# A decoder block with 32 routed experts in fp32 on one core: expert blocks of up to 32 tokens computed in four column tiles, and a weight ring with two places for the first four chunks

## What was changed

A block whose expert has at most 32 tokens left runs "narrow": its first product puts the four groups of output columns into four 32-wide column tiles of one PSUM bank, and its second product splits the contraction over two further tiles. Other blocks stay in two 64-wide tiles, in another order of the four products and another grouping of the columns. The one-hot matrices of a narrow block name each token twice, so that the parts are summed when the block is added. TensorE picks the form by branches at run time. The weight ring is laid out by the parity of the expert: chunks 0 to 3 have two places each, chunks 4 to 11 one place each, and the order of the loads is as before. A load of chunks 4 to 11 now waits for the same chunk of the expert before.

```diff
-    SPAN = RING + EXTRA
-    TURN = next(n for n in range(1, NE) if PER_E * n % SPAN == 0)
-    assert PER_E == RING and MOE0 % RING == 0 and NE % TURN == 0
+    NARROW = SLOTS // 2
+    assert PER_E == RING and MOE0 % RING == 0 and NE % 2 == 0 and EXTRA == PER_E - KD
...
-        SC = [psum("SC0"), psum("SC1")]
+        HH = ctx.enter_context(nc.psum_tensor("SC", [P, 2, 512], F32))
+        SC = [HH[:, 0, :], HH[:, 1, :]]
...
-        def slot_of(e, ch):
-
-            return (PER_E * e + ch) % SPAN
+        def slot_of(odd, ch):
+
+            return ch + (RING if odd and ch < EXTRA else 0)
+
+        def arrival(odd, ch):
+
+            return arrived_odd[ch] if odd and ch < EXTRA else arrived[ch]
...
-            def later_chunks(e, e_mod, chunks, after):
-
-
+            def later_chunks(e, odd, second):
 
                 prev = sp.value_load(blk_t[0:1, bass.ds(e, 1)], min_val=1, max_val=NBLK * NE)
                 earlier = sp.value_load(early_t[0:1, bass.ds(e, 1)], min_val=0, max_val=NBLK * NE)
-                for ch in chunks:
-                    old = ch + PER_E * (after + 1) - SPAN
-                    if old == KD - 1:
+                for ch in range(EXTRA, PER_E):
+                    if ch == KD - 1:
                         sp.wait_ge(h_psum, prev)
-                    elif old == PER_E - 1:
+                    elif ch == PER_E - 1:
                         sp.wait_ge(y_psum, prev)
                     else:
-                        sp.wait_ge(ring_free, earlier * (PER_E - 2) + (old if old >= KD else old + 1))
-                    expert_chunk(e + after, e_mod + after, ch)
-
-            with sp.Fori(0, NE // TURN - 1) as turn:
-                for j in range(1, TURN + 1):
-                    later_chunks(turn * TURN + j, j, range(EXTRA, PER_E), 0)
-                    later_chunks(turn * TURN + j, j, range(EXTRA), 1)
-
-            for e in range(NE - TURN + 1, NE):
-                later_chunks(e, e % TURN, range(EXTRA, PER_E), 0)
-                if e < NE - 1:
-                    later_chunks(e, e % TURN, range(EXTRA), 1)
+                        sp.wait_ge(ring_free, earlier * (PER_E - 2) + (ch if ch >= KD else ch + 1))
+                    expert_chunk(e, odd, ch)
+
+                if second:
+                    for ch in range(EXTRA):
+                        expert_chunk(e + 1, 1 - odd, ch)
+
+            with sp.Fori(0, NE // 2 - 1) as pair:
+                for j in range(2):
+                    later_chunks(pair * 2 + (j + 1), 1 - j, True)
+            later_chunks(NE - 1, 1, False)
...
-            def bias():
-
-                for q, bank in enumerate((HG, HL)):
-                    for half in range(2):
-                        last = mm(bank[64 * half:64 * half + 64, :], sel_e[:, :],
-                                  b1all[:, q * D + half * HD:q * D + (half + 1) * HD],
-                                  start=True, stop=False, tile_position=(0, 64 * half), skip_group_check=True)
-                last.then_inc(biased, 1)
+            def quarter(rows, q):
+
+                return rows.rearrange("p (g q n) -> p g q n", g=2, q=4)[:, :, q, :]
+
+            def hidden(wide, lhs, rows, **flags):
+
+                for q in range(4):
+                    if wide:
+                        half, j = divmod(q, 2)
+                        out_, at = HH[64 * half:64 * half + 64, j, :], (0, 64 * half)
+                    else:
+                        out_, at = HH[32 * q:32 * q + 32, 0, :], (0, 32 * q)
+                    last = mm(out_.rearrange("p (g n) -> p g n", g=2), lhs[:, 0:SLOTS if wide else NARROW],
+                              quarter(rows, q), tile_position=at, skip_group_check=True, **flags)
+                return last
+
+            def bias(wide):
+                hidden(wide, sel_e, b1all, start=True, stop=False).then_inc(biased, 1)
...
+            cnt0 = pe.value_load(cnt_t[0:1, 0:1], min_val=1, max_val=T)
+            with pe.If(cnt0 > NARROW):
+                bias(True)
+            with pe.Else():
+                bias(False)
...
-            def expert_block(turn, e_mod, num):
-
+            def expert_block(pair, odd, num, cnt, b):
+
+                after = pe.value_load(next_t[0:1, bass.ds(b * NE + (pair * 2 + odd), 1)], min_val=1, max_val=NBLK * NE - 1)
+                next_hot = pe.value_load(hot_t[0:1, bass.ds(after, 1)], min_val=0, max_val=2 * NBLK - 1)
                 pe.wait_ge(xgT_scaled, num)
 
                 def chunk_arrived(ch):
 
-                    seen = (e_mod // 2 + 1) * 16 + (0 if e_mod % 2 else per_slot[ch])
-                    pe.wait_ge((arrived, arrived_odd)[e_mod % 2][ch], turn * (TURN // 2 * 16) + seen)
+                    if ch < EXTRA:
+                        pe.wait_ge(arrival(odd, ch), pair * 16 + (16 + (0 if odd else per_slot[ch])))
+                    else:
+                        pe.wait_ge(arrival(odd, ch), pair * 32 + (16 * (odd + 1) + per_slot[ch]))
 
                 def weights(ch, lo, hi):
-                    return ring[:, slot_of(e_mod, ch), lo:hi]
-
-                for k in range(KD):
-
-                    chunk_arrived(k)
-                    for q, bank in enumerate((HG, HL)):
+                    return ring[:, slot_of(odd, ch), lo:hi]
+
+                def first_product(wide):
+                    for k in range(KD):
+                        chunk_arrived(k)
+                        lhs = xgT[:, k % 4, k // 4, :]
+                        last = hidden(wide, lhs, weights(k, 0, 2 * D), start=False, stop=(k == KD - 1))
+                        last.then_inc(h_psum if k == KD - 1 else ring_free, 1)
+
+                def second_product(wide):
+                    for k in range(KD):
+                        ch = KD + k // 2
+                        if k % 2 == 0:
+
+                            chunk_arrived(ch)
                         for half in range(2):
-                            last = mm(bank[64 * half:64 * half + 64, :], xgT[:, k % 4, k // 4, :],
-                                      weights(k, q * D + half * HD, q * D + (half + 1) * HD),
-                                      start=False, stop=(k == KD - 1), tile_position=(0, 64 * half),
-                                      skip_group_check=True)
-                    if k == KD - 1:
-                        last.then_inc(h_psum, 1)
-                    else:
-                        last.then_inc(ring_free, 1)
+                            if wide:
+                                r0, n, lhs = 64 * half, SLOTS, actT[:, k % 4, k // 4, :]
+                                first, final = k == 0, k == KD - 1
+                            else:
+
+                                r0, n = 64 * half + 32 * (k % 2), NARROW
+                                lhs = actT.rearrange("p m h s -> p m (h s)")[:, k % 2, (k // 2) * NARROW:(k // 2 + 1) * NARROW]
+                                first, final = k < 2, k >= KD - 2
+                            last = mm(YB[r0:r0 + n, :], lhs,
+                                      weights(ch, (k % 2) * D + half * HD, (k % 2) * D + (half + 1) * HD),
+                                      start=first, stop=final, tile_position=(0, r0), skip_group_check=True)
+                        if k == KD - 1:
+                            last.then_inc(y_psum, 1)
+                        elif k % 2 == 1:
+                            last.then_inc(ring_free, 1)
+
+                with pe.If(cnt > b * SLOTS + NARROW):
+                    first_product(True)
+                with pe.Else():
+                    first_product(False)
...
-                bias()
+                with pe.If(next_hot < NBLK):
+                    bias(True)
+                with pe.Else():
+                    bias(False)
...
+                with pe.If(cnt > b * SLOTS + NARROW):
+                    second_product(True)
+                with pe.Else():
+                    second_product(False)
+
+            with pe.Fori(0, NE // 2) as pair:
+                for j in range(2):
+                    cnt = pe.value_load(cnt_t[0:1, bass.ds(pair * 2 + j, 1)], min_val=1, max_val=T)
+                    before = pe.value_load(blk_t[0:1, bass.ds(pair * 2 + j, 1)], min_val=0, max_val=NBLK * NE)
                     with pe.Fori(0, NBLK) as b:
                         with pe.If(cnt > b * SLOTS):
-                            expert_block(turn, j, pe.snap(before + (b + 1)))
+                            expert_block(pair, j, pe.snap(before + (b + 1)), cnt, b)
...
                 here = dve.snap(b * NE + e)
-                after = dve.value_load(next_t[0:1, 0, bass.ds(here, 1)], min_val=0, max_val=NE)
-                b_after = dve.value_load(next_t[0:1, 1, bass.ds(here, 1)], min_val=0, max_val=NBLK - 1)
+                hot_here = dve.value_load(hot_t[0:1, bass.ds(here, 1)], min_val=0, max_val=2 * NBLK - 1)
+                after = dve.value_load(next_t[0:1, bass.ds(here, 1)], min_val=1, max_val=NBLK * NE - 1)
```

(69 more changed lines are left out.)

## The computation

```python
D_MODEL = 1024; SEQ = 256; N_EXPERTS = 32; TOP_K = 4; D_EXPERT = 1024

h += (1 + gate1(c)) * token_mixer(n)
n  = RMSNorm(h) * (1 + scale2(c)) + shift2(c)
logits = n @ w_router + b_router
top_v, top_i = lax.top_k(logits, TOP_K); gate = softmax(top_v)
for e in experts, rows xb = the tokens that chose e:
    hcat = xb @ w1[e] + b1[e]                      # w1[e]: 1024 x 2048, float32, 8 MB
    glu = minimum(hcat[:, :D_EXPERT], 7.0)
    lin = clip(hcat[:, D_EXPERT:], -7.0, 7.0)
    act = glu * sigmoid(1.702 * glu) * (lin + 1.0)
    y = act @ w2[e] + b2[e]                        # w2[e]: 1024 x 1024, float32, 4 MB
    h[tokens] += (1 + gate2(c)) * gate * y
out = RMSNorm(h)
```

## Baseline

| what | before |
|---|---|
| time, median of 3 | 1387.96 us (1387.67 to 1388.63) |
| profiled execution: its time / its span | 1388.45 us / 1386.7 us |
| TensorE busy | 1317.4 us (95%) |
| bytes moved by DMA | 464.91 MB, mean 335 GB/s |
| expert weight loads | 384 of 1,024 KB |
| first product, 35 blocks | 496.3 us busy |
| second product, 35 blocks | 249.6 us busy |
| first and last time the first product's result is clamped | 372.8 us, 1356.7 us |

### Its profile

The page is one execution under the profiler, slowest core; times in us unless marked ns, Lnnn a source line. Parts: engine busy times, 40 slices in busy tenths (PEclk is TensorE's granted clock), DMA queues, the critical chain, the costliest instruction groups (busy, mean ns, idle before and its releaser), DMA issues.

```text
span 1386.7 us, 19122 instructions
## 1 busy us (share of the span) xinstructions
PE 1317.4 (95%) x6216; PEld 565.2 (41%) x6217; DVE 317.6 (23%) x722; ACT 215.6 (16%) x397; POOL 14.5 (1%) x41
## 2 busy tenths in 40 slices
PE   5999999997999999999999999999999999999995
PEld 1887767763333333333333333333333332333332
DVE  1144221324222112211222122211222111221213
ACT  1122221102111111111111111111111111111112
POOL 3000000000000000000000000000000000000000
PEclk9999999998799999999999999999999999999998
DMA  9996434434789995489999999999999999999960
GB/s 342 291 375 204 152 122 182 182 137 182 281 352 417 417 419 199 172 349 420 418 417 417 417 419 419 417 419 416 417 419 418 419 418 417 416 417 419 419 250 30
DMA packets 108130, 464.91 MB, mean 335 GB/s; under 512 B 15652, under 2 KB 35240, under 8 KB 72232
## 3 DMA queue, kind: packets, MB, share of 16 engines
q1 hardware_dynamic: 107128, 462.49, 84.3%
q0 software_dynamic: 496, 1.26, 0.3%
q10 hardware_dynamic: 480, 0.79, 0.2%
HBM read 463.47 MB, written 1.05 MB: 335 GB/s over the span
## 4 chain that ended last, share of the span: by engine, by line
PE 68%; SPq 16%; DMA 11%; issue 2%; DVE 1%; ACT 1%; DVEq 0%; ACTq 0%
PE SC L1136 23%; SPq L498 14%; PE PJ L1175 11%; DMA stage<-in_exp_w_dram 10%; PE PJ L673 8%; PE SC L1097 3%; PE PJ L1082 3%; PE PJ L679 3%; PE PJ L931 2%; PE PT L1106 2%; PE OB L729 1%; PE OB L1106 1%; PE SC L849 1%; DMA xres<-in_x_dram 1%; PE PJ L1090 1%
## 5 line engine op out<-in xcount | busy, mean ns | idle before, releaser
L1136 PE MATMUL SC<-stage 128*64 128x512 f32 x2240 | 496.3, 596 | 23.4 <-DMA stage<-in_exp_w_dram 13.4
L1136 PEld LDWEIGHTS SC<-stage 128*64 128x64 f32 x2240 | 160.9, 137 | 357.2 <-issue 312.6
L1175 PE MATMUL PJ<-stage 128*64 128x512 f32 x1120 | 249.6, 598 | 0.0
L1175 PEld LDWEIGHTS PJ<-stage 128*64 128x64 f32 x1120 | 77.5, 137 | 170.5 <-issue 170.5
L1777 DVE TENSOR_SCALAR stage<-SC 128x512 f32<-128x512 f32 x35 | 24.2, 692 | 527.2 <-PE SC L1136 527.2
L673 PE MATMUL PJ<-nT,stage 128*128 128x256 f32 x512 | 115.8, 385 | 2.2 <-DVE nT L1485 2.2
L673 PEld LDWEIGHTS PJ<-nT,stage 128*128 128x128 f32 x512 | 97.1, 192 | 24.0 <-issue 11.1
L1387 ACT ACTIVATE stage<-stage 128x512 f32<-128x512 f32 x35 | 22.0, 629 | 396.2 <-DVE stage L1777 396.2
L1097 PE MATMUL SC<-stage 32*64 32x512 f32 x288 | 73.0, 626 | 0.0
L1082 PE MATMUL PJ<-ntok,stage 128*64 128x512 f32 x288 | 69.8, 606 | 0.0
L1393 ACT ACTIVATE stage<-PJ 128x512 f32<-128x512 f32 x35 | 20.9, 597 | 293.6 <-PE PJ L1175 293.6
(11 more groups left out here) (320 smaller groups left out, 770.2 us busy)
## 6 DMA issues: line engine op xcount, KB each, us to landing
stage<-in_exp_w_dram SPq DMA_DIRECT2D x384, 1024.0 KB, 19.3
stage<-in_ada_w_dram SPq DMA_DIRECT2D x24, 1024.0 KB, 10.9
stage<-in_w_in_dram SPq DMA_DIRECT2D x19, 1024.0 KB, 9.7
stage<-in_w_out_dram SPq DMA_DIRECT2D x4, 1024.0 KB, 4.9
stage<-in_w_in_dram SPq DMA_DIRECT2D x8, 256.0 KB, 5.0
stage<-in_w_up_nsa_dram SPq DMA_DIRECT2D x1, 2048.0 KB, 9.0
stage<-in_w_up_ml_dram SPq DMA_DIRECT2D x1, 2048.0 KB, 7.9
xres<-in_x_dram SPq DMA_DIRECT2D x1, 1024.0 KB, 16.0
```

What stands on the lines that cost most here:

```text
L1136: last = mm(bank[64 * half:64 * half + 64, :], xgT[:, k % 4, k // 4, :], weights(k, q * D + half * HD, q * D + (half + 1) * HD), start=Fal ...
L1175: last = mm(YB[64 * half:64 * half + 64, :], actT[:, k % 4, k // 4, :], weights(ch, (k % 2) * D + half * HD, (k % 2) * D + (half + 1) * HD ...
```

## Expected

Loads were taken to bound the expert loop, with TensorE holding them back at second blocks. From 1388 us, 30 us of recovered loading and 6 us at the end gave 1352 us, range 1335 to 1376.

## Timing with the edit

Change in run time: -1.1%.

The changed kernel takes 1373.21 us (median of 4 runs, 1369.5 to 1377.93) against 1387.88 us: ratio 0.9892, 95% interval 0.9861 to 0.9922. The profiled execution has a span of 1373.6 us against 1386.7 us. The 4 runs of the kernel before lay within 1.0 us of each other, the 4 of the changed kernel within 8.4 us; 19 later runs of the kernel before lay within 4.2 us.

What follows compares the result with a forecast made beforehand.

Steps and rivals of the forecast that it cites:

- the lost loading between 520 and 610 us: Expert loop, second blocks: loads fall to 166, 262 and 221 GB/s, 604 GB/s missing over 30 us each, 43 us lost.
- That the loads bound the loop, and that TensorE holds them back where an expert has a second block: Expert loop: one expert's loads take 30.1 us, one block 28.1 us on TensorE, which falls behind at second blocks.
- That a narrow block takes 18 to 22 us: Narrow blocks on TensorE: 4 to 7 us off the first product, half of it off the second, giving 18 to 22 us.
- about 30 us of the 43 back: Second blocks in the expert loop: narrow blocks recover about 30 us of the 43 us of lost loading.
- The price of the ring: Weight loads: chunks 4 to 11 get less lead, costing 5 to 10 us at the loop's start, some at second blocks.
- The end: After the last load, near 1339 us: 47 us remain, which a narrow last block shortens by about 6 us.
- The strongest way to the other side: Wide blocks: neighbouring products sharing a column tile may lose overlap and, with shorter lead, lengthen stalls: 1402 us; slower 0.09.

## Review

### Why the forecast had the direction right and the size wrong

The forecast was 1352 us, 36 us less: 30 us out of the lost loading between 520 and 610 us, and 6 us at the end. It came to 14.7 us (1387.88 to 1373.21), and all of it was won at the end: when expert 30 began, the changed kernel was still 6.0 us late.

- **That the loads bound the loop, and that TensorE holds them back where an expert has a second block,** was right. Where the loads ran at 418 GB/s they still do, and the time saved there in narrow blocks became waiting: TensorE's busy share fell from 95% to 83%. The forecast read 604 GB/s as missing in the three stretches from 520 to 610 us; three times 418 less 166, 262 and 221 is 605, which changes nothing.
- **That a narrow block takes 18 to 22 us** was right. The first product takes 7.07 us instead of 13.95, the second 3.64 instead of 7.09, and narrow blocks take 20.2 to 21.5 us from start to start where no transfer holds them up. The Trainium skill, "TensorEngine Tiling (Array Packing)", section "Available Configurations", lists four tiles of 128 rows by 32 columns. The trace agrees: in four such tiles instead of two of 64 columns the first product took 7.07 us instead of 13.95.
- **The step that failed is "about 30 us of the 43 back".** From expert 8 to expert 30 the last chunks landed 4.7 us later than before, not 30 earlier. At expert 7's last chunk the miss was 35.8 us (30 sooner forecast, 5.8 later measured), and it has two parts.
  - **TensorE's own added time, which the forecast put at nothing: 16.6 us.** This is the main cause of the measured outcome: it ate all that the narrow blocks saved ahead of the steady part. The second block of expert 6 is the last place where TensorE holds the loads back before experts 8 to 30. From its first product to the second block of expert 6 TensorE took 232.4 us before (357.3 to 589.8) and 231.9 us with the change. Two narrow blocks, expert 2 and the second block of expert 5, saved 13.3 us there; the other blocks gave back 12.8, and the first product had started 3.8 us later, so the block began at 593.0 us instead of 589.8. The 12.8 us went for the most part into 2.2 to 3.7 us of idle time ahead of each new expert (0.2 to 0.7 before) and into first products at a granted clock of 0.89 to 0.90, 15.6 to 15.7 us long instead of 14.0. A large part comes from two dependent table reads and a branch, by which TensorE learns the form of the next block's bias. With both left out the kernel took 1363.55 us, 9.7 less, and the second block of expert 6 began 11 us sooner; the last chunks of experts 8 to 30 landed 6.5 us earlier than in the kernel before instead of 4.7 later. With the reads moved to just before the bias it took 1385.46 us: the idle time then stood ahead of the second product, five of six wide ones took 8.6 to 8.8 us instead of 7.1 at a lower clock, and that product releases weight places.
  - **Too much counted on the narrow blocks and the ring: 19.3 us.** 23 of 35 blocks are narrow, but only two of the eight ahead of expert 6's second block. Had nothing been given back and the start been as before, that block would have begun 13.3 us sooner; with the measured 28.3 us from there to expert 7's last landing (25.7 before) the loads would have been 10.7 us ahead, not 30. That is an estimate from these times.
- **The price of the ring**, put at 5 to 10 us at the start and some at the second blocks, was of about the right size: the new ring alone, with all blocks wide, made the kernel before slower by 0.57% (1396.9 us), about 8 us. At the start it put expert 2's last chunk 10.1 us back, but TensorE reached the second block of expert 6 as early as before, so the time was lost at the second blocks. Chunks 8 to 11 of an expert wait for the second product of the expert before, so from the start of expert 6's second block to expert 7's last landing 36.0 us went by (589.6 to 625.6), 25.7 us with the old ring. In the changed kernel the narrow second block shortens that to 28.3 us; with the narrow form and the old ring it was 23.9.
- **The ring and the narrow form can't be judged apart.** The new ring lets one loop body hold two experts instead of four. With the narrow form and the old ring, over four experts, the kernel took 1389.71 us and gained nothing; with the new ring and TensorE's body over four experts it took 1394.67 us. Both fetched instructions throughout the loop, 91 packets against 17, and stood idle 8 to 14 us at every fourth expert; in the changed kernel the last packet starts at 424 us. The four-expert body with one form, as in the kernel before, had no such idle time, with 18 packets. So the 8 us of the ring buy a body that need not be fetched again. The Trainium skill, "Runtime: NRT & Kernel Launch", section "Instruction fetch mechanics", gives TensorE 128 KiB of instruction memory, refilled in blocks of 16 KiB, and says that a taken branch to a target outside the current window of two pages waits for a fetch. The trace agrees on the blocks: the packets average 16 KB (1.49 MB over 91). The section also calls this memory a FIFO (first in, first out). Read as one that fetches its code anew at each turn of a loop, that does not hold here: with the body over two experts the loop ran on from 424 us to 1357 us without one more packet, and the measurement decides.
- **The end** was put at 6 us and brought 19.1 us (101.5 to 82.4 us from expert 30's first product). I shortened one block; two are narrow, the second block of expert 30 and the only block of expert 31, and both stand on the path that ends last. This mis-sized term hides what came of the rest: with an end as long as before the kernel would be 6 us slower than before. That the kernel came out faster at all is owed to it, and as far as the forecast goes that is luck.
- **The strongest way to the other side**, that wide blocks lose their overlap because neighbouring products share a column tile and the kernel takes 1402 us, did not occur: 14.00 us against 13.95 where the clock is full.

Left open: whether the rest of the idle time ahead of an expert (without the reads 62.7 us in all are left of 116.4, up to 3.8 us at one expert) comes from jumps over the longer body, and how much of the 9.7 us belongs to the branch rather than to the reads. Neither was tried by itself.

### What to carry to other kernels

When two limits lie a few per cent apart, work out what the faster engine does on the path between the stalls, block by block, with the registers and branches that choosing a form at run time needs: here idle time and the clock that it lowered ate 12.8 of 13.3 us. Then count how many of the faster blocks stand ahead of the stall at all. Code size is a resource as well: doubling a loop body's forms may make it too long to be kept, and the instruction packets on the page, together with idle time at the loop's turn that no transfer explains, show it. At the end of a kernel, count every block behind the last bottleneck; a faster form is worth its full saving there.

### What the runs showed of the hardware that was not expected

- With a loop body that is fetched again, 91 instruction packets in all, TensorE stood idle 8.5 to 13.6 us at each turn; with the body half as long, 17 packets and none behind 424 us, it stood idle 2.2 to 5.9 us ahead of a new expert, at the turn or not.
- An idle time of 2.2 to 4 us ahead of a first product was often followed by a granted clock of 0.5 for part of it. The stretches of two first products of the changed kernel (experts 4 and 5):

```profile
485.80:501.40 15.60, 15.60 (x66) 6.32 (x68) 0.00 (x1) 1.28 (x1) 0.00 (x0) 0.90 1.02 413
517.60:531.60 14.00, 14.00 (x66) 5.95 (x68) 0.00 (x0) 1.28 (x1) 0.00 (x0) 1.00 1.03 415
```

  and the start and the rest of the first one:

```profile
485.80:488.90 3.10, 3.10 (x8) 1.03 (x9) 0.00 (x0) 1.28 (x1) 0.00 (x0) 0.50 0.99 400
489.10:501.30 12.20, 12.20 (x60) 5.26 (x59) 0.00 (x0) 0.00 (x0) 0.00 (x0) 1.00 1.03 417
```

  2.6 us of idle time stood ahead of the first and 2.2 us ahead of the second; one lost 1.6 us to the clock and the other nothing. The Trainium skill, "TensorE: Matmul & The Clock Gate", section "What's actually happening", says that the clock is throttled by default and released by activity. The trace agrees: 0.5 right behind the idle time, 1.0 again while the product went on. The dips differ between executions of the same loop: in the kernel with only the first bias moved ahead, expert 4's first product took 14.0 us behind 2.6 us of idle time, and expert 6's took 17.0 us behind 3.3 us, where the changed kernel took 15.6 and 14.0 us behind idle times of the same length. That would fit the wider spread of the changed kernel's runs (8.4 us against 1.0), but it was not tested.
